# HGRN2 levels: one product per level for both directions, current keys in one buffer, four PSUM banks in rotation

## The chip, the core and the metric

One core of one Trainium2 chip runs the whole program. The metric is the device time of one execution in microseconds (us). TensorE is called PE in the rows (its weight loads PEld), VectorE DVE, ScalarE ACT, GpSimd POOL.

## What is computed

The program is a two-layer hybrid backbone over 384 tokens (128 context, 256 latent). In each layer a token mixer has three branches; the change touches only the HGRN2 branch, a gated linear recurrence that runs forward and backward, with 4 heads of 128 key and 128 value channels. Cut to what matters, the reference for one direction is:

```python
q, k, logf = [a.reshape(bsz, n, t, h, dk) for a in (q, k, logf)]   # t = 16 tokens a chunk
b = jnp.cumsum(logf, axis=2)
e = b[:, :, :, None] - b[:, :, None, :]
e = jnp.where(_causal(t)[:, :, None, None], e, -jnp.inf)
att = jnp.einsum('bnthk,bnshk,bntshk->bntsh', q, k, jnp.exp(e))
o = jnp.einsum('bntsh,bnshv->bnthv', att, v)
contrib = jnp.einsum('bnshk,bnshv->bnhkv', k * jnp.exp(b_last[:, :, None] - b), v)
s_in, s_fin = _state_scan(jnp.exp(b_last)[..., None], contrib, s0)
o = o + jnp.einsum('bnthk,bnhkv->bnthv', q * jnp.exp(b), s_in)
```

and both directions are added: `y_f + flip(y_b)`, the backward one on flipped inputs with its own keys and decays.

## The kernel before

Tokens lie in the free dimension, 3 tiles of 128. The kernel doesn't use chunks of 16. The decay between a question at t and a key at s is a product of per-channel factors, so the 128x128 matrix `att` of a tile and head is built by levels h = 1, 2, 4, ... 64 (`LEVELS`). At level h the tokens are cut into pairs of neighbouring blocks of h tokens; forward, questions of the second block meet keys of the first; backward, the other way round. `qa` holds the questions of both directions times the decay from the block's edge, `kk` the keys times theirs, and `fd` the decay of a whole block (in its first place of each block). Each is 2 directions x 4 heads x 384 tokens, so one direction has 1536 elements in a partition.

`hgrn` on PE issues, for each of 14 pairs (level, direction) in `HG_LEVELS`, one matmul for each tile and head (12, fp32, each two records in the trace), with all 128 keys as weights and the 64 asking columns as moving data (line 831). Pair j writes banks 6 and 7 or 4 and 5 in turn. `hgrn` on DVE answers each pair with: questions times block decay (line 1863, 768 elements), keys times block decay (line 1864, 768), a `copy_predicated` (line 1872) that takes the wanted part of the product from PSUM into `att`, and after the second direction of a level the block decays' own product (line 1879, 1536 elements at h = 1, halving each level). The semaphore `hg_u` counts updates, `hg_c` emptied products, `hg_m` products. The product of pair j waits for `hg_u` of `max(j + 1, 2)` and `hg_c` of `max(3, j + 2)`: it needs the updates up to pair j - 2, not those of pair j - 1.

Between the products PE runs parts of the big input projections (`fill(l, "hg", slot)`): `SLOTS["hg"]` gives a weight to each of 18 slots, one ahead of the products, 14 behind a product each, 3 around the states, and `Plan.slots` deals the parts out by them. A part is one unit of 128x1024 fp32 weights. SP loads it (`raw`), ACT rounds it to fp32r (`whi`, line 1141), POOL subtracts to get the rest (`wlo`, line 597), and PE multiplies three times (hi x hi, hi x lo, lo x hi). There are 6 sets of buffers, and ACT rounds 4 units ahead.

Before this stage, in phase `hd`, ACT writes tanh of the forget gates of head and direction into `kk`, and `hgrn_in` on DVE makes `fd` (line 1828) and `kk` (line 1829) from it, 8 times each, then the questions.

Of the kernel before, what the change touches and what calls it, by code (L numbers as in the profile page):

```python
# [116 lines left out]
SLOTS = {"hg": (10,) * 15 + (8,) * 3, "n0": (40, 72, 10, 6), "ml": (1,) * 8, "nm": (4, 1, 1), "si": (1,) * 6,  # L117
# [21 lines left out]
for _name, _w in (("bmod", 72), ("ln", 48), ("normg", 12), ("convw", 18), ("convb", 6), ("row", 4),  # L139
# [7 lines left out]
         "gate_t": 44, "gated": 44, "hg_c": 17, "hg_i": 1, "hg_k": 4, "hg_m": 17, "hg_p": 4, "hg_s": 4, "hg_t": 4,  # L147
         "hg_u": 16, "ln_acc": 6, "ln_bc": 6, "ln_mean": 3, "ln_out": 24, "ln_rs": 3, "ln_s": 21, "ln_sq": 24, "ln_std": 3,
# [7 lines left out]
HG_LEVELS = tuple((h, d) for h in LEVELS for d in range(2))  # L156
HG_STATES = ((0, 1), (1, 2), (0, 0), (1, 0))
assert len(SLOTS["hg"]) == len(HG_LEVELS) + 4


def build(nc, ins, outs):
    ctx = ExitStack()
    with ctx:
# [21 lines left out]
        hmask = sb("hmask", [P, 2, len(LEVELS), P // 2], U8)  # L185
# [40 lines left out]
        (pos, hmask_in), _ = region(arena, ("pos", [P, KC, NL_TOK]), ("hmask_in", [P, 2, len(LEVELS), P // 2]))  # L226
# [20 lines left out]
        kT = (kT0, kT1)  # L247
        sil = [att[:, n, :, :].rearrange("p a b -> p (a b)") for n in range(2)]
# [32 lines left out]
        ps = [banks8[:, i, :] for i in range(8)]  # L281

# [334 lines left out]
        def _(pe):  # L617
# [194 lines left out]
            def hgrn(l):  # L812
# [47 lines left out]

                pe.wait_ge(hg_u, 2 + len(HG_LEVELS) + passed(hg_u))
                pe.wait_ge(hg_c, 3 + len(HG_LEVELS) + passed(hg_c))
# [271 lines left out]
        def _(act):  # L1134
# [354 lines left out]
            for l in range(L):  # L1489
# [12 lines left out]
                for item, part, ends in my().parts["hd"]:  # L1502
# [13 lines left out]
                    elif what == "hf":  # L1516
                        d, h = b // NH, b % NH

                        def body(n, bank):
                            return af(kk[:, d, h, :], bank[:, 0:T], ACT.Tanh, scale=0.5)  # L1520
# [880 lines left out]
```

## Time and profile before

| | us |
|---|---|
| median of 3 runs | 2505.63 (2503.87 to 2509.98) |
| span of the profiled execution | 2502.2 |
| median less span | 3.4 |
| HGRN2 levels, layer 0, on PE | 501.96 to 604.36 |
| HGRN2 levels, layer 1, on PE | 1723.36 to 1819.31 |

The span goes from the first to the last instruction of one profiled execution; the profile gives no other time for that execution, so its own time is its span. The stage of the change is 198.4 us long over both layers. In the rows "x24" is a count, a bracket behind a row is the idle time ahead of it and what ended it.

### The profile page before, as it was taken

The page shows a single profiled execution, that of the slowest core. Times are in us where ns is not written, and L with a number is a line of the kernel's source. Part 1 is how long each engine was busy: PE and PEld are TensorE (multiplying, and loading weights), DVE is VectorE, ACT ScalarE, POOL GpSimd, SP SyncE. Part 2 cuts the span into 40 slices and gives each one's busy share as a digit, 9 for nine tenths or more (in the row PEclk, how much of TensorE's full clock was granted, in tenths as well). Part 3 has the DMA queues.
Part 4 walks back from the last instruction along what each step waited for, and adds up shares of the span by engine and source line. Part 5 has one row for each costly group of instructions (what it writes and reads, how often), then busy time and mean ns, then how long its engine had stood idle before and what let it go on. Part 6 is the DMA issues. An engine that isn't in the chain of part 4 may idle for free.

```text
span 2502.2 us, 35186 instructions
## 1 busy us (share of the span) xinstructions
PE 2350.6 (94%) x13306; PEld 2177.1 (87%) x13306; DVE 1170.4 (47%) x1730; ACT 998.8 (40%) x1512; POOL 1432.5 (57%) x604
## 2 busy tenths in 40 slices
PE   5999998999989998999999999999998998999997
PEld 2899998889877888999989999887988778989997
DVE  4343317475563366544234342383647436654422
ACT  5434336322544543532254333543243444352322
POOL 4777655545455665655548775464443656555552
PEclk8999999999999999999999999999999999999998
DMA  6444433333334333333335443342232433333332
GB/s 245 160 160 160 146 124 135 113 104 123 114 123 133 127 129 123 121 126 124 123 123 171 162 169 125 116 142 99 86 117 85 151 113 103 113 133 127 125 116 72
DMA packets 95590, 322.88 MB, mean 129 GB/s; under 512 B 11104, under 2 KB 17504, under 8 KB 95200
## 3 DMA queue, kind: packets, MB, share of 16 engines
q1 hardware_dynamic: 88128, 312.02, 36.4%
q10 hardware_dynamic: 7328, 8.97, 1.1%
q8 instruction: 97, 1.59, 0.2%
q14 instruction: 37, 0.30, 0.0%
HBM read 316.75 MB, written 4.20 MB: 128 GB/s over the span
## 4 chain that ended last, share of the span: by engine, by line
PE 46%; issue 23%; POOL 22%; DVE 5%; ACT 2%; DMA 1%; POOLq 0%; SPq 0%; ACTq 0%; DVEq 0%
POOL wlo L597 22%; PE ps L630 11%; PE ps L632 10%; PE ps L631 10%; PE ps L639 2%; PE ps L831 1%; PE ps L779 1%; PE ps L780 1%; PE ps L781 1%; PE ps L1065 1%; PE ps L1066 1%; PE ps L1067 1%; PE ps L646 1%; ACT whi L1141 1%; PE ps L915 1%
## 5 line engine op out<-in xcount | busy, mean ns | idle before, releaser
L597 POOL TENSOR_TENSOR wlo<-raw,whi 128x1024 fp32r<-128x1024 f32 (+2 forms) x600 | 1432.3, 2400 | 1032.2 <-ACT whi L1141 1007.5
L1141 ACT CAST whi<-raw 128x1024 fp32r<-128x1024 f32 (+1 forms) x600 | 617.7, 1038 | 890.8 <-DMA raw<-in_w_f 422.7
L630 PE MATMUL ps<-h_hi,whi 128*128 128x384 f32 x2176 | 746.4, 343 | 13.6 <-POOL wlo L597 6.8
L632 PE MATMUL ps<-h_hi,wlo 128*128 128x384 f32 x2176 | 734.3, 337 | 0.0
L631 PE MATMUL ps<-h_lo,whi 128*128 128x384 f32 x2176 | 734.1, 337 | 0.0
L630 PEld LDWEIGHTS ps<-h_hi,whi 128*128 128x128 f32 x2176 | 413.9, 190 | 31.5 <-issue 9.6
L631 PEld LDWEIGHTS ps<-h_lo,whi 128*128 128x128 f32 x2176 | 414.0, 190 | 5.4 <-issue 0.8
L632 PEld LDWEIGHTS ps<-h_hi,wlo 128*128 128x128 f32 x2176 | 413.4, 190 | 0.0
L630 PE MATMUL ps<-act_hi,whi 128*128 128x384 f32 x704 | 238.4, 339 | 3.0 <-DVE vb L1691 2.5
L632 PE MATMUL ps<-act_hi,wlo 128*128 128x384 f32 x704 | 237.9, 338 | 0.0
L631 PE MATMUL ps<-act_lo,whi 128*128 128x384 f32 x704 | 237.8, 338 | 0.0
L1688 DVE SCALAR_TENSOR_TENSOR sb<-tb,ps 128x384 f32<-128x384 f32 x88 | 48.7, 554 | 254.7 <-ACT tb L1231 254.6
L1695 DVE CAST act_hi<-vb 128x384 fp32r<-128x384 f32 (+1 forms) x88 | 153.0, 1739 | 7.8 <-DVE vb L1691 6.1
L639 PE MATMUL ps<-whi,cond_s 128*4 128x512 f32 x288 | 123.2, 428 | 34.2 <-POOL wlo L597 27.0
L630 PEld LDWEIGHTS ps<-act_hi,whi 128*128 128x128 f32 x704 | 132.7, 189 | 3.7 <-issue 3.7
L631 PEld LDWEIGHTS ps<-act_lo,whi 128*128 128x128 f32 x704 | 132.8, 189 | 0.0
L632 PEld LDWEIGHTS ps<-act_hi,wlo 128*128 128x128 f32 x704 | 132.8, 189 | 0.0
L1691 DVE SCALAR_TENSOR_TENSOR vb<-sb,ps 128x384 f32<-128x384 f32 x88 | 48.8, 554 | 175.9 <-PE ps L632 174.0
L639 PE MATMUL ps<-wlo,cond_s 128*4 128x512 f32 x288 | 116.9, 406 | 0.0
L1758 DVE SCALAR_TENSOR_TENSOR x<-ps,mod,x 128x128 f32<-128x128 f32 x96 | 35.5, 413 | 164.7 <-PE ps L632 164.3
L779 PE MATMUL ps<-whi,h_hi 128*128 128x512 f32 x240 | 96.1, 400 | 0.8 <-issue 0.8
L780 PE MATMUL ps<-whi,h_lo 128*128 128x512 f32 x240 | 94.9, 395 | 0.0
(291 smaller groups left out, 2875.2 us busy)
## 6 DMA issues: line engine op xcount, KB each, us to landing
raw<-in_w_f SPq DMA_DIRECT2D x232, 512.0 KB, 3.2
raw<-in_w_in SPq DMA_DIRECT2D x216, 512.0 KB, 3.2
raw<-in_w_down SPq DMA_DIRECT2D x64, 512.0 KB, 3.2
raw<-in_w_down SPq DMA_DIRECT2D x32, 384.0 KB, 2.9
raw<-in_w_branch SPq DMA_DIRECT2D x24, 512.0 KB, 3.2
raw<-in_w_mod SPq DMA_DIRECT2D x16, 512.0 KB, 5.2
raw<-in_w_out SPq DMA_DIRECT2D x16, 512.0 KB, 3.2
x<-in_x ACTq DMA_DIRECT2D x1, 1536.0 KB, 6.5
```

The lines of the kernel that those rows point to most:

```text
L597: nc.gpsimd.tensor_tensor(wlo[s][:, 0:w], raw[s][:, 0:w], whi[s][:, 0:w].bitcast(F32), ALU.subtract).then_inc(w_split, 1)
L630: mm(out, hi_, xh[:, xc, :], start=start and n == 0, stop=False)
L631: mm(out, hi_, xl[:, xc, :], start=False, stop=False)
L632: last = mm(out, lo_, xh[:, xc, :], start=False, stop=stop and n == len(chunks) - 1)
L639: last = mm(bank[0:4, :], cond_s[:, 2 * m + c, :], w[s][:, c * MIX:(c + 1) * MIX], start=(m == 0 and c == 0 and w is whi), stop=(m == 3 an ...
L779: mm(out, xh, wh, start=(c == 0), stop=False)
L780: mm(out, xl, wh, start=False, stop=False)
L1141: act.copy(whi[s][:, 0:w], raw[s][:, 0:w]).then_inc(w_hi, 1)
L1688: step(stt(sbf[jj][:, :], tb[jj][:, :], 1.0, ps[2 * jj][:, 0:T], ALU.add, ALU.mult))
L1691: stt(vb[jj][:, :], sbf[jj][:, :], 0.5, ps[2 * jj + 1][:, 0:T], ALU.mult, ALU.mult).then_inc(gated, 1)
L1695: step(cp(act_hi[:, at_f, :], vb[jj][:, :].unsqueeze(1)))
L1758: last = stt(x[:, n, a:b_], bank[:, a:b_], mod[:, col + n, gi:gi + 1], x[:, n, a:b_], ALU.mult, ALU.add)
```

## The change

There are now 7 products instead of 14. At level h, a single buffer (`kk`, direction 0) holds the *current* keys: the forward key where a token lies in a first block, the backward key where it lies in a second one. The moving data is taken alternately from both directions of `qa` (`asks_by_half`), so all 128 columns ask, each in its direction. From one level to the next half of the tokens change direction: the keys that turn are exchanged between the two buffers of `kk` by way of a free region (`spare`, in `y_hg`), and all that need it get their block decay. ACT and `hgrn_in` write the first placement by parity of the token (`by_parity`). Each of the three tiles' products has a bank of its own out of 4 in rotation (`level_bank`), and is emptied by its own `copy_predicated` of 512 elements. The product of level j waits for all updates of level j - 1, and its tile t for the emptying of the product four banks back. The slots are 11, those behind products with double weight.

```diff
-SLOTS = {"hg": (10,) * 15 + (8,) * 3, ...
+SLOTS = {"hg": (10,) + (20,) * 7 + (8,) * 3, ...
...
+        def level_bank(j, t):
+            return ps[4 + (NT * j + t) % 4]
+        def by_half(tensor, offset, turn_, h, inner, pair_step=1):
+            return bass.AP(tensor, offset, [[2 * DIR, P], [2 * h * pair_step, DIR // (2 * h * pair_step)], [turn_, 2],
+                                            [inner, h]])
+        def asks_by_half(h, at_, n):
+            return bass.AP(qa, DIR + at_, [[2 * DIR, P], [2 * h, n // (2 * h)], [h - DIR, 2], [1, h]])
+        def by_parity(d, h):
+            return bass.AP(kk, d * DIR + h * T, [[2 * DIR, P], [2, T // 2], [(1 - 2 * d) * DIR + 1, 2]])
...
-                for j, (h, d) in enumerate(HG_LEVELS):
-                    pe.wait_ge(hg_u, max(j + 1, 2) + passed(hg_u))
-                    pe.wait_ge(hg_c, max(3, j + 2) + passed(hg_c))
+                for j, h in enumerate(LEVELS):
+                    pe.wait_ge(hg_u, j + 2 + passed(hg_u))
                     for t in range(NT):
+                        pe.wait_ge(hg_c, NT + max(0, NT * j + t - 3) + passed(hg_c))
                         for g in range(NH):
-                            n = t * NH + g
-                            bank = (6, 4)[j % 2] + n // 8
-                            asks = qa[:, d, g, cols(t)].rearrange("p (b two h) -> p b two h", two=2, h=h)
-                            last = mm(ps[bank][:, n % 8 * 64:n % 8 * 64 + 64], kk[:, d, g, cols(t)],
-                                      asks[:, :, 1 - d, :], start=True, stop=True)
+                            last = mm(level_bank(j, t)[:, g * P:(g + 1) * P], kk[:, 0, g, cols(t)],
+                                      asks_by_half(h, g * T + t * P, P), start=True, stop=True)
                     last.then_inc(hg_m, 1)
                     fill(l, "hg", 1 + j)
...
-                        ts(fd[:, d, h, :], kk[:, d, h, :], om[:, b:b + 1], lbp[:, b:b + 1], ALU.mult, ALU.add)
-                        ts(kk[:, d, h, :], kk[:, d, h, :], nom[:, b:b + 1], om[:, b:b + 1], ALU.mult,
-                           ALU.add).then_inc(post, 1)
+                        mine = by_parity(d, h)
+                        ts(fd[:, d, h, :].rearrange("p (a b) -> p a b", b=2), mine, om[:, b:b + 1], lbp[:, b:b + 1],
+                           ALU.mult, ALU.add)
+                        ts(mine, mine, nom[:, b:b + 1], om[:, b:b + 1], ALU.mult, ALU.add).then_inc(post, 1)
...
+                for j, h in enumerate(LEVELS):
+                    if j:
+                        step.done()
+                    step(cp(spare(h), turned_keys_of(h, 1)))
+                    dve.wait_ge(hg_m, NT + j + 1 + passed(hg_m))
+                    step.done()
+                    asks, kept = asks_by_half(h, 0, DIR), kept_keys(h)
+                    step(tt(turned_keys_of(h, 1), turned_keys_of(h, 0), turned_decays(h), ALU.mult))
+                    tt(asks, asks, asked_decays(h), ALU.mult)
+                    step.done()
+                    cp(turned_keys_of(h, 0), spare(h))
+                    tt(kept, kept, kept_decays(h), ALU.mult).then_inc(hg_u, 1)
+                    if j == 0:
+                        dve.wait_ge(hg_c, NT + passed(hg_c))
+                    for t in range(NT):
+                        nc.vector.copy_predicated(
+                            att[:, t, :, :], hmask[:, j:j + 1, :].to_broadcast([P, NH, P]),
+                            level_bank(j, t).rearrange("p (g s) -> p g s", s=P)).then_inc(hg_c, 1)
+                    dve.wait_ge(hg_u, 2 + j + 1 + passed(hg_u))
+                    both = halves(fd[:, :, :, :].rearrange("p d g t -> p (d g t)"), h)
+                    step(tt(both[:, :, 0, 0:1], both[:, :, 0, 0:1], both[:, :, 1, 0:1], ALU.mult))
```

PE at the first products of layer 0, before: two products (kk as weights, qa as moving data, 12 matmuls each) with the first slot, one unit of the modulation weights, between them.

```order
L831 MATMUL ps<-qa,kk 128x64 [waits hg_c,hg_u]
L831 MATMUL ps<-qa,kk 128x64 x11
L639 MATMUL ps<-whi_59,cond_s 4x512 [waits w_split,evac]
L639 MATMUL ps<-wlo_65,cond_s 4x512
L639 MATMUL ps<-whi_59,cond_s 4x512
L639 MATMUL ps<-wlo_65,cond_s 4x512
L831 MATMUL ps<-qa,kk 128x64 [waits hg_c,hg_u]
L831 MATMUL ps<-qa,kk 128x64 x11
```

The same place in the changed kernel (lines 873, 684 and 824 are 831, 639 and 779 of before):

```order
L873 MATMUL ps<-qa,kk 128x128 [waits hg_c,hg_u]
L873 MATMUL ps<-qa,kk 128x128 x3
L873 MATMUL ps<-qa,kk 128x128 [waits hg_c]
L873 MATMUL ps<-qa,kk 128x128 x3
L873 MATMUL ps<-qa,kk 128x128 [waits hg_c]
L873 MATMUL ps<-qa,kk 128x128 x3
L684 MATMUL ps<-whi_59,cond_s 4x512 [waits w_split,evac]
L684 MATMUL ps<-wlo_65,cond_s 4x512
L684 MATMUL ps<-whi_59,cond_s 4x512
L684 MATMUL ps<-wlo_65,cond_s 4x512
L824 MATMUL ps<-whi_60,h_hi 128x512 [waits w_split]
```

The second product is gone; the next one stands behind this unit and two more of 18 matmuls each. The two layers' slots behind the seven products hold now, in units (mod is a modulation unit of 4 matmuls, turn 4 small ones, mv and mo units of 18, mq and mk units of 24): layer 0: mod+2 mv; mod+2 mo; mod+mo+mod; mo+turn+mq; 4 mod+mq+turn+mq; 2 mod+mq; 2 mod+mk+turn+mk. Layer 1: mv+mod+mv; mv+mod+mo; mo+mod+mo; mod+mo; turn+2 mq; 2 mq; 2 mk.

DVE at the first level of layer 0, before (both directions of h = 1):

```order
L1863 TENSOR_TENSOR qa<-qa,fd 128x768 [waits dve_step,hg_m]
L1864 TENSOR_TENSOR kk<-kk,fd 128x768
L1872 COPY_PREDICATED att<-hmask,ps 128x768 [waits hg_c]
L1863 TENSOR_TENSOR qa<-qa,fd 128x768 [waits hg_m]
L1864 TENSOR_TENSOR kk<-kk,fd 128x768
L1872 COPY_PREDICATED att<-hmask,ps 128x768
L1879 TENSOR_TENSOR fd<-fd 128x1536 [waits hg_u]
```

and in the changed kernel:

```order
L1902 COPY y_hg<-kk 128x768
L1906 TENSOR_TENSOR kk<-kk,fd 128x384x2 [waits dve_step,hg_m]
L1907 TENSOR_TENSOR qa<-qa,fd 128x768x2
L1909 COPY kk<-y_hg 128x384x2 [waits dve_step]
L1910 TENSOR_TENSOR kk<-kk,fd 128x384x2
L1914 COPY_PREDICATED att<-hmask,ps 128x512 [waits hg_c]
L1914 COPY_PREDICATED att<-hmask,ps 128x512 x2
L1919 TENSOR_TENSOR fd<-fd 128x1536 [waits hg_u]
```

The multiplications cover the same 3072 elements, in three instructions for four; two copies of 768 elements came in, and `hg_u`, for which the next product waits, is raised once, behind line 1910.

## Rows read from the trace of the kernel before

**Rows 1.** The page: span, and busy time of each engine.

```profile
span 2502.2 us, 35186 instructions
PE 2350.6 (94%) x13306; PEld 2177.1 (87%) x13306; DVE 1170.4 (47%) x1730; ACT 998.8 (40%) x1512; POOL 1432.5 (57%) x604
```

**Rows 2.** The page: the chain that ended last, by engine.

```profile
PE 46%; issue 23%; POOL 22%; DVE 5%; ACT 2%; DMA 1%; POOLq 0%; SPq 0%; ACTq 0%; DVEq 0%
```

**Rows 3.** Line 831, the level products: who waited for them (us, times).

```profile
  DVE qa L1863: 59.6, 21
```

**Rows 4.** Timeline of PE, layer 1: start, us, instructions.

```profile
1805.62 2.79 PE L831 MATMUL ps<-qa,kk 128*128 128x64 f32 x24
1808.21 0.42 PE L630 MATMUL ps<-h_hi,whi 128*128 128x384 f32 x1
...
1812.46 2.79 PE L831 MATMUL ps<-qa,kk 128*128 128x64 f32 x24
```

**Rows 5.** Timeline of PE, layer 0, twelve fp32 matmuls with 128 moving columns.

```profile
605.24 2.84 PE L868 MATMUL ps<-v,att 128*128 128x128 f32 x24
607.91 1.95 PE L857 MATMUL ps<-hs,qa 128*128 128x128 f32 x16
```

**Rows 6.** Timeline of PE, layer 0, the work between products.

```profile
508.19 0.48 PE L779 MATMUL ps<-whi,h_hi 128*128 128x512 f32 x1
...
516.44 2.79 PE L831 MATMUL ps<-qa,kk 128*128 128x64 f32 x24
519.04 0.43 PE L639 MATMUL ps<-whi,cond_s 128*4 128x512 f32 x1
...
520.00 2.79 PE L831 MATMUL ps<-qa,kk 128*128 128x64 f32 x24
...
551.65 1.05 PE L646 MATMUL ps<-pick,modrow 4*128 4x2 f32 x8
```

**Rows 7.** Busy time by engine in the level stages of both layers.

```profile
501.00:605.00 104.00, 102.32 (x667) 91.06 (x667) 74.51 (x50) 29.75 (x41) 59.37 (x23) 1.00 0.34 118
1722.00:1820.00 98.00, 97.13 (x642) 89.79 (x641) 65.40 (x51) 21.48 (x30) 39.58 (x16) 1.00 0.25 89
```

The columns are stretch, length, PE, PEld, DVE, ACT, POOL, granted clock, DMA share, GB/s.

**Rows 8.** DVE's groups by form, layer 0, 501 to 605: busy us, mean ns.

```profile
L1864 DVE TENSOR_TENSOR kk<-kk,fd 128x768 f32<-128x768 f32 x14 | 26.4, 1887 | 0.0
L1863 DVE TENSOR_TENSOR qa<-qa,fd 128x768 f32<-128x768 f32 x14 | 22.6, 1613 | 28.2 <-PE ps L831 28.1
```

**Rows 9.** The same of layer 1, 1722 to 1820.

```profile
L1863 DVE TENSOR_TENSOR qa<-qa,fd 128x768 f32<-128x768 f32 x14 | 24.6, 1757 | 31.7 <-PE ps L831 31.6
L1864 DVE TENSOR_TENSOR kk<-kk,fd 128x768 f32<-128x768 f32 x14 | 17.6, 1259 | 0.0
```

**Rows 10.** Timeline of DVE, layer 0, single instructions.

```profile
499.41 0.69 DVE L1854 TENSOR_TENSOR att<-ps,ident 128x512 f32<-128x512 f32 x1 [13.57 <-PE ps L820]
506.93 1.87 DVE L1872 COPY_PREDICATED att<-hmask,ps 128x768 f32<-128x768 uint8 x1
509.50 0.94 DVE L1864 TENSOR_TENSOR kk<-kk,fd 128x768 f32<-128x768 f32 x1
519.27 3.16 DVE L1863 TENSOR_TENSOR qa<-qa,fd 128x768 f32<-128x768 f32 x1 [5.45 <-PE ps L831]
541.10 0.94 DVE L1864 TENSOR_TENSOR kk<-kk,fd 128x768 f32<-128x768 f32 x1
541.97 0.97 DVE L1872 COPY_PREDICATED att<-hmask,ps 128x768 f32<-128x768 uint8 x1
```

**Rows 11.** Timelines of POOL, ACT and DVE in phase hd, layer 0.

```profile
453.65 14.24 POOL L597 TENSOR_TENSOR wlo<-raw,whi 128x1024 fp32r<-128x1024 f32 x5 [8.04 <-ACT whi L1141]
...
451.76 0.49 ACT L1525 ACTIVATE q<-ps 128x384 f32<-128x384 f32 x1 [8.90 <-DVE q L1835]
465.74 1.56 ACT L1531 COPY v<-ps 128x512 f32<-128x512 f32 x3 [3.66 <-PE ps L781]
...
441.71 0.47 DVE L1828 TENSOR_SCALAR fd<-kk,om,lbp 128x384 f32<-128x384 f32 x1
```

More of the change, by code:

```diff
@@ L155 @@
 LEVELS = (1, 2, 4, 8, 16, 32, 64)
-HG_LEVELS = tuple((h, d) for h in LEVELS for d in range(2))
 HG_STATES = ((0, 1), (1, 2), (0, 0), (1, 0))
-assert len(SLOTS["hg"]) == len(HG_LEVELS) + 4
+assert len(SLOTS["hg"]) == len(LEVELS) + 4
 def build(nc, ins, outs):
@@ L859, in inter @@
                     return last
-                pe.wait_ge(hg_u, 2 + len(HG_LEVELS) + passed(hg_u))
-                pe.wait_ge(hg_c, 3 + len(HG_LEVELS) + passed(hg_c))
+                pe.wait_ge(hg_u, 2 + len(LEVELS) + passed(hg_u))
+                pe.wait_ge(hg_c, NT + NT * len(LEVELS) + passed(hg_c))
                 clear("hg", 2, 3)
@@ L1519, in body @@
                         def body(n, bank):
-                            return af(kk[:, d, h, :], bank[:, 0:T], ACT.Tanh, scale=0.5)
+                            return af(by_parity(d, h), bank[:, 0:T].rearrange("p (a b) -> p a b", b=2), ACT.Tanh,
+                                      scale=0.5)
                     elif what == "hq":
@@ L1855, in hgrn @@
                        ident[:, :].unsqueeze(1).to_broadcast([P, NH, P]), ALU.mult).then_inc(hg_c, 1)
-                for j, (h, d) in enumerate(HG_LEVELS):
-                    dve.wait_ge(hg_m, 3 + j + 1 + passed(hg_m))
-                    if d == 0:
+                for j, h in enumerate(LEVELS):
+                    if j:
                         step.done()
-                    qh, kh, fh = (halves(flat(a, d), h) for a in (qa, kk, fd))
-                    nb = NH * T // (2 * h)
-                    whole = lambda two: fh[:, :, two, 0:1].to_broadcast([P, nb, h])
-                    tt(qh[:, :, 1 - d, :], qh[:, :, 1 - d, :], whole(d), ALU.mult)
-                    tt(kh[:, :, d, :], kh[:, :, d, :], whole(1 - d), ALU.mult).then_inc(hg_u, 1)
-                    lev = LEVELS.index(h)
-                    first = (6, 4)[j % 2]
-                    dst = att[:, :, :, :].rearrange("p t g s -> p (t g) s").rearrange(
-                        "p n (b two h) -> p n b two h", two=2, h=h)[:, :, :, 1 - d, :]
-                    got = banks8[:, first:first + 2, :].rearrange("p a b -> p (a b)")[:, 0:NT * NH * 64]
-                    if j == 0:
-                        dve.wait_ge(hg_c, 3 + passed(hg_c))
-                    nc.vector.copy_predicated(
-                        dst, hmask[:, d, lev:lev + 1, :].to_broadcast([P, NT * NH, 64]).rearrange(
-                            "p n (b h) -> p n b h", h=h),
-                        got.rearrange("p (n b h) -> p n b h", n=NT * NH, h=h)).then_inc(hg_c, 1)
-                    if d == 1:
-                        dve.wait_ge(hg_u, 2 + j + 1 + passed(hg_u))
-                        both = halves(fd[:, :, :, :].rearrange("p d g t -> p (d g t)"), h)
-                        step(tt(both[:, :, 0, 0:1], both[:, :, 0, 0:1], both[:, :, 1, 0:1], ALU.mult))
@@ L2249, in constants @@
     neg = np.stack([np.where(s <= t, 0.0, NEG), np.where(s >= t, 0.0, NEG)], 1).astype(np.float32)
[L2250 to L2255 removed]
+    hm = np.stack([(s // (2 * h) == t // (2 * h)) & (s // h != t // h) for h in LEVELS], 1).astype(np.float32)
     keep = np.ones((P, NT, C1), np.float32)
```

39 lines of the change are left out of this document (26 added, 13 removed).

## The prediction

> **What bounds the kernel now.** I read the page first, then the chain, then what surrounds the level products. TensorE is busy for 2350.6 of 2502.2 us, GpSimd for 57% and VectorE for 47% [rows 1]. The chain that ended last is almost all TensorE's: 46% are its matmuls, 23% issue, and GpSimd's 22% are splits that it runs beside them; VectorE has 5% [rows 2]. So what TensorE does not have to do is worth its full price, as long as nobody is late for it. In the level stages that holds too: TensorE is busy 102.3 of 104 us in layer 0 and 97.1 of 98 in layer 1 [rows 7]. Nobody keeps the products waiting there. It is VectorE that waits for them, 59.6 us in 21 places [rows 3]. The reader should keep one thing from rows 7: VectorE is busy 74.5 and 65.4 us of these windows, so it is the second engine by a margin of only 30 us a layer.
>
> **What is removed.** A product of one direction, with what it costs the matmuls around it, is read as a step: from one product's start to the next is 1812.46 - 1805.62 = 6.84 us, with one unit of 24 matmuls between them; that unit takes 24 x 0.1735 = 4.16 us (the spacing of its kind), so a product is worth 2.68 us [rows 4]. Fourteen a layer are 37.5 us. The new product has 128 moving columns and not 64. Twelve fp32 matmuls with 128 columns stand in the trace already: start to next start 607.91 - 605.24 = 2.67 us [rows 5], against 1808.21 - 1805.62 = 2.59 for 64 columns [rows 4]. The width is nearly free, because the 24 weight loads of 128 columns pace both. So a new product is worth 2.76 us, seven are 19.3, and TensorE saves 18.2 us a layer, **36.4 us** in both. At h = 1 the moving columns now jump between two buffers at each column, which no row shows; between 0 and one doubled product a layer (2.7 us) I take 0, because the weight load paces the stream.
>
> **What is added on VectorE.** Free of contention, 768 elements of a multiplication take 0.94 us, 0.87 from start to start (541.10 to 541.97) [rows 10]. The new level has two of these and one of 1536 (1.67). A copy inside SBUF has one source; 384 elements of a one-source instruction take 0.47 us [rows 11], so 768 lie between 0.47 and 0.94, and I take 0.6, twice. Emptying: three pieces of 512 out of PSUM at about 0.63 (0.69 for such a multiplication, 0.97 for 768 of the predicated copy) are 1.9; the 1.87 us that it took at the two smallest levels [rows 10] goes, since the target is contiguous now. With 0.4 for waits inside the engine a level costs 6.9 us, 4.3 of them between the end of the product and `hg_u` (turned keys, questions, copy back, kept keys), 2.6 behind it, and then the block decays (1.7, 0.9, 0.5, 0.3 and so on, 3.7 a layer). At h = 1 the operands hop from buffer to buffer with every element. Bounds: nothing, or the factor of two that small runs cost the predicated copy (1.87 against 0.97), which would be 3.3 us; I take 2. That is 54 us a layer, where the same reckoning gives 44 before.
>
> The microarchitecture page of the Trainium skill (Vector Engine (DVE) Microarchitecture Reference, section Measured stream behaviour on trn2) says that a port keeps its rate only for runs of at least two adjacent words, and gives 1.98 ns a column where all three operands hop. By it, as an estimate, the 3072 elements of the first level would take about 2.8 us more, where I take 2. The trace speaks half against it: at h = 1 the keys of before lie two words apart, and 509.50 shows 0.94 us, the same as at h = 4 [rows 10].
>
> **Contention.** An SBUF multiplication on VectorE takes either 0.94 us or up to 3.16 [rows 10], and GpSimd's splits explain it: in layer 0 with 23 splits in the window, line 1863 and 1864 took 49.0 us for 28 x 0.94 = 26.3, 22.7 us of waiting; in layer 1 with 16 splits 42.2 us, 15.9 of waiting [rows 7 to 9]. That is 0.99 us a split both times. A free instruction waits for at most one split, 3.16 - 0.94 = 2.2 us. There were 35 instructions a layer that could wait (28 and 7 of line 1879); there will be 42, closer together. 0.99 x 42 / 28 = **1.5 us a split**. Bounds: 1.25 (0.99 x 35/28, no growth) and 2.2 (each split catches one in full).
>
> **The sum by level.** Behind a product TensorE has its slot, then it needs `hg_u` of that level. A unit of 18 is 4.1 us (8.25 for two with the edge), a modulation unit 0.95, a turn 1.0 [rows 6], a unit of 24 is 4.2 [rows 4]. The slots behind the seven products are thus 9.1, 9.1, 6.0, 9.4, 13.4, 6.1, 11.4 us in layer 0 and 9.1, 9.1, 9.1, 5.1, 9.5, 8.4, 8.4 in layer 1, with 24 and 17 splits (3, 3, 3, 2, 6, 3, 4 and 3, 3, 3, 2, 2, 2, 2). VectorE needs behind the end of each product 4.3 us plus its share of waits, 60% of the level's, and is late itself where the tail of the level before (2.6 + decays + 40%) outlasts the next product of 2.76. Layer 0: level 1 ends its chain at 9.0, the slot at 9.1, no stall; the tail ends at 15.1, when the next product has long ended at 11.9; the second chain ends at 22.1, the slot at 21.0: 1.1 us. Going on like this the third stalls 3.5 (slot 6.0), the fourth and fifth nothing, the sixth 0.9, and ahead of the `att` products, which need the last emptying too, 2.5. Sum 8.0. Layer 1: 1.1, 0.4, 3.1 (slot 5.1), 0.8: 5.4. Together **13.4 us** given back. At 1.25 us a split it is about 8; with no contention it is 0, for 54 us of free work lie under 81 (layer 0: 64.5 + 6 x 2.76) and 75 us of TensorE. At 2.2 it is 106 against 81 and 91 against 75, 40 us in all.
>
> In phase hd the 16 `TENSOR_SCALAR` of a layer (0.47 us) read or write hopping elements. Cost 0 to 0.4 each, 0 to 6 us. What hides it: ACT's wait for `q` (8.90 us, until 451.76) grows with it, and so the splits behind it start later; the first of them begins at 453.65 and takes 2.85 (14.24 / 5), TensorE needs it 4.1 us before 465.74, at 461.6: slack 5.1 us [rows 11]. VectorE itself then idles 13.57 us before line 1854 [rows 10]. I take 0; without cover it is up to 1 us a layer at 6 us, and the whole cost where the slack is smaller than read.
>
> Net: 36.4 - 13.4 = 23.0 us, against the profiled span 2502.2 -> 2479.2. The median of the runs is 3.4 us above that span; 2505.6 - 23.0 = **2482.6 us**.
>
> **The rivals.**
> *VectorE never keeps TensorE waiting* (stalls up to 5 us in all): 2469 to 2474. For it: 54 us of free work a layer, and slots of 9 us over chains of 4.3. Against: slots 6.0 and 5.1 and the contention in rows 8. Chance 0.22.
> *VectorE becomes the bound throughout.* Its 42 instructions meet GpSimd's splits each in full; at 1.8 us a split or more stalls are 24 to 36 us: 2493 to 2505, with little or nothing left. For it: the 3.16 us rows. Against: 0.99 a split in both layers. Chance 0.16.
> *Slower.* The same lock with one mechanism more: each split catches one instruction in full, 2.2 us, in both layers. From about 2.05 us a split the loss passes the 36.4 saved, at 2.2 it is 40: 2509; with the hopping at its upper end 2515. Chance 0.03.
> *Hopping at its upper ends* (the page's rule above, applied by mechanism: the first placement by parity and level one at twice the time). The first level's chain grows by 1.3 more, phase hd by 6 with 1 uncovered, and a doubled product: about 5 us a layer, 2493. Nothing in the trace shows it, 509.50 speaks against. Chance 0.14. This is the microarchitecture page's rule of the Trainium skill, section Measured stream behaviour on trn2.
> *The forecast*, stalls of 6 to 22 us: 2475 to 2492, chance 0.45.
>
> **How the numbers follow.** The range for 8 in 10 drops most of the third rival's upper half and the lowest edge: 2470 to 2499. About 0.3%, 7.5 us, is what a measurement can tell from no change here. Faster by more than that (below 2498) is the forecast, the first rival, nearly all of the hopping one and half of the second: 0.88. Within 0.3%: 0.09. Slower: 0.03.
>
> **What would show it.** Line 873: 336 records (7 x 24 x 2) at about 0.11 us spacing with 128 columns, equal at all levels. Level stage on TensorE about 92 us in layer 0 and 83 in layer 1, not 102.4 and 96.0. Waits of line 873 on line 1910 or 1914, the longest behind slot 3 of layer 0 and slot 4 of layer 1. VectorE's busy time in the stage over 85%, 1.5 us a split over 0.94 us for 768 elements. In phase hd line 1872 near 0.47 us and no wait of TensorE for `wlo`. I am wrong if stalls pass 22 us, if the product is slower than 2.9 us, or if the saved time is lost behind the stage, in TensorE's waits for `wlo`.

## The result, and the profile after

The changed kernel takes 2499.6 us (median of 20 runs, 2486.1 to 2512.1), the kernel before 2506.9 beside it (20 runs). The ratio is 0.9966, with a 95% interval from 0.9952 to 0.9979: about 7 to 8.5 us faster, where the prediction had 23. The forecast of 2482.6 us missed, and 2499.6 lies just above its range of 2470 to 2499. The direction was right, the size about a third of what was said.

The page's span, its first line and its chain by engine answer to [rows 1, 2]:

```profile
span 2505.6 us, 34528 instructions
PE 2339.3 (93%) x12970; PEld 2160.3 (86%) x12970; DVE 1220.9 (49%) x1758; ACT 1004.5 (40%) x1512; POOL 1438.3 (57%) x604
PE 38%; issue 31%; POOL 25%; DVE 2%; ACT 2%; DMA 1%; POOLq 0%; SPq 0%; DVEq 0%; ACTq 0%
```

TensorE has 336 matmuls fewer and is busy 11.3 us less; VectorE is busy 50 us more. The chain gives VectorE less than before, 2% for 5%, although the level stages will show TensorE waiting for it; so the reader should not look for the cause there. This one execution's span is 3.4 us longer than that of before, while the medians say 7.3 us less: the 20 times of one kernel lie up to 14 us (before) and 26 us (changed) apart. So what follows measures stages. They repeat better, 100.6 and 87.2 us here against 100.9 and 87.1 in the kernel with tanh written adjacently, whose edit does not touch them; behind a long wait, though, a stage can shift by almost 1 us. Totals are left to the medians.

The level stage runs from the first level product to the first transposition behind the last level. Windows of exactly these stretches in the changed kernel answer to [rows 7] (length, PE, PEld, DVE, ACT, POOL, granted clock, DMA share, GB/s):

```profile
507.66:608.29 100.63, 89.82 (x493) 76.43 (x494) 85.10 (x63) 29.32 (x39) 63.40 (x22) 0.93 0.36 120
1732.57:1819.81 87.24, 81.29 (x462) 72.81 (x463) 76.83 (x63) 21.10 (x28) 41.44 (x15) 0.98 0.29 97
```

The same stretches took 102.40 and 95.95 us before (501.96 to 604.36, 1723.36 to 1819.31). So 10.5 us are won in the stages, 1.8 in layer 0 and 8.7 in layer 1; forecast were 92 and 83 us. TensorE now idles 10.8 us in layer 0. The timeline of PE shows where; these are the products of layer 0, answering to [rows 4, 6]:

```profile
507.66 4.22 PE L873 MATMUL ps<-qa,kk 128*128 128x128 f32 x24 [0.88 <-DVE att L1897]
511.58 0.53 PE L684 MATMUL ps<-whi,cond_s 128*4 128x512 f32 x1
...
536.42 4.28 PE L873 MATMUL ps<-qa,kk 128*128 128x128 f32 x24 [3.45 <-DVE kk L1910]
...
575.95 2.84 PE L873 MATMUL ps<-qa,kk 128*128 128x128 f32 x24
578.55 0.47 PE L684 MATMUL ps<-whi,cond_s 128*4 128x512 f32 x1
...
591.30 5.49 PE L873 MATMUL ps<-qa,kk 128*128 128x128 f32 x24 [6.46 <-DVE kk L1910]
596.44 0.77 PE L684 MATMUL ps<-whi,cond_s 128*4 128x512 f32 x1
```

The reader is to see three things. An undisturbed product takes 578.55 - 575.95 = 2.60 us to the next instruction; the 2.76 of the prediction also holds what a product costs the work around it. The third and the seventh wait for the kept keys (L1910), 3.45 and 6.46 us; in layer 1 the fourth and the fifth do, 3.79 and 1.23 us: 14.9 us in four waits. And three products are slow by themselves: the first (3.92 us to the next instruction), and those right behind a long wait, 4.04 and 5.14 us.

VectorE's timeline ahead of the 6.46 us wait, and GpSimd's beside it, answer to [rows 10]:

```profile
578.83 2.90 DVE L1906 TENSOR_TENSOR kk<-kk,fd 128x768 f32<-128x768 f32 x1 [0.18 <-PE ps L873]
581.66 3.94 DVE L1907 TENSOR_TENSOR qa<-qa,fd 128x1536 f32<-128x1536 f32 x1
585.52 2.70 DVE L1909 COPY kk<-y_hg 128x768 f32<-128x768 f32 x1
588.15 3.09 DVE L1910 TENSOR_TENSOR kk<-kk,fd 128x768 f32<-128x768 f32 x1
591.16 1.95 DVE L1914 COPY_PREDICATED att<-hmask,ps 128x512 f32<-128x512 uint8 x3
```

```profile
523.58 18.68 POOL L642 TENSOR_TENSOR wlo<-raw,whi 128x1024 fp32r<-128x1024 f32 x6 [12.20 <-ACT whi L1183]
...
560.76 32.70 POOL L642 TENSOR_TENSOR wlo<-raw,whi 128x1024 fp32r<-128x1024 f32 x11 [1.82 <-ACT whi L1183]
```

GpSimd's splits come in trains here, six and eleven without a pause. Trains are not new: the timeline of GpSimd before has one of four and one of five at about the same places.

```profile
519.22 11.60 POOL L597 TENSOR_TENSOR wlo<-raw,whi 128x1024 fp32r<-128x1024 f32 x4 [13.90 <-ACT whi L1141]
...
558.60 13.14 POOL L597 TENSOR_TENSOR wlo<-raw,whi 128x1024 fp32r<-128x1024 f32 x5 [2.28 <-ACT whi L1141]
```

Inside a train of the changed kernel each of the four instructions between the product and `hg_u` takes 1.9 to 2.2 us more than it does alone: 2.90 for 0.96, 3.94 for 1.75, 2.70 for 0.55, 3.09 for 0.95. The chain is 12.4 us long, and 4.0 where no split runs (542.78 to 546.75). From the product's end (578.55) to the next product it is 12.7 us. A slot of 9.1 us in such a train leaves a wait of about 3.4 us, a slot of 6.1 one of 6.5. The copy waits as long as the multiplications do, while the emptying out of PSUM (three pieces, 1.95 us) is not touched. The splits suffer too: 18.68 / 6 = 3.1 us each, against 2.35 alone.

### The profile page after: what moved, and what is told of

Read it like the earlier page. It is cut to its first block, busy times and chain, and to the rows that moved or that the text cites. A ratio compares the mean times of both kernels' runs of the same rounds, so it can differ in the third digit from the quotient of the medians.

```text
span 2505.6 us, 34528 instructions
## 1 busy us (share of the span) xinstructions
PE 2339.3 (93%) x12970; PEld 2160.3 (86%) x12970; DVE 1220.9 (49%) x1758; ACT 1004.5 (40%) x1512; POOL 1438.3 (57%) x604
## 4 chain that ended last, share of the span: by engine, by line
PE 38%; issue 31%; POOL 25%; DVE 2%; ACT 2%; DMA 1%; POOLq 0%; SPq 0%; DVEq 0%; ACTq 0%
POOL wlo L642 25%; PE ps L675 12%; PE ps L677 11%; PE ps L676 11%; PE ps L684 2%; ACT x L1258 1%; PE ps L691 1%; DMA raw<-in_w_f 0%; PE ps L1107 0%; PE ps L1108 0%; PE ps L1109 0%; DMA pick<-in_pick 0%; ACT whi L1183 0%; PE ps L713 0%; DVE x L1706 0%
## 5 line engine op out<-in xcount | busy, mean ns | idle before, releaser
L1740 DVE TENSOR_TENSOR act_lo<-vb,act_hi 128x384 fp32r<-128x384 f32 (+1 forms) x88 | 165.0, 1875 | 6.6
L1738 DVE CAST act_hi<-vb 128x384 fp32r<-128x384 f32 (+1 forms) x88 | 103.8, 1180 | 7.8 <-DVE vb L1734 6.1
```

What stands on the lines that cost most here:

```text
L1738: step(cp(act_hi[:, at_f, :], vb[jj][:, :].unsqueeze(1)))
L1740: tt(act_lo[:, at_f, :], vb[jj][:, :].unsqueeze(1), act_hi[:, at_f, :].bitcast(F32), ALU.subtract).then_inc(act_done, 1)
```

## The experiments

Every kernel is the changed one with a single edit, but the last two. Four of them leave something out, so that their output is not the reference's: half of the questions at h = 1, most of the low parts of the weights (twice), and the copies. Beside each stood runs of the kernel before; a ratio is to those. "Stages" are the two level stages as defined above, and "waits" the waits of level products for L1910 or its like. The stage of layer 1 holds one unit more (24 matmuls, about 4.2 us) in the kernels with even slots and with three edits; see there.

| kernel | median, us | ratio to before, 95% | stages, us | waits, us |
|---|---|---|---|---|
| before | 2506.9 | 1 | 102.4 + 96.0 | 0 |
| changed | 2499.6 | 0.9966 (0.9952 to 0.9979) | 100.6 + 87.2 | 14.9 |
| adjacent questions at h = 1 | 2494.3 | 0.9949 (0.9929 to 0.9969) | 98.4 + 86.8 | 15.0 |
| tanh written adjacently | 2495.8 | 0.9963 (0.9946 to 0.9981) | 100.9 + 87.1 | 14.9 |
| splits cut down | 2477.7 | 0.9893 (0.9867 to 0.9920) | 84.6 + 80.0 | 0 |
| matmuls in the waits | 2502.1 | 0.9977 (0.9961 to 0.9994) | 97.9 + 85.9 | 6.1 |
| even slots | 2493.2 | 0.9937 (0.9914 to 0.9960) | 97.1 + 86.1 | 7.8 |
| turned keys made early | 2494.4 | 0.9933 (0.9909 to 0.9958) | 100.7 + 84.4 | 12.3 |
| no copies | 2488.8 | 0.9916 (0.9892 to 0.9940) | 97.4 + 81.9 | 8.2 |
| three edits together | 2491.4 | 0.9929 (0.9911 to 0.9946) | 98.1 + 84.8 | 4.7 |
| before, splits cut down | 2503.6 | 0.9988 (0.9964 to 1.0012) | 101.4 + 95.9 | 0 |

**GpSimd's splits cut down.** For the units between the level products GpSimd subtracts 128 of 1024 columns (0.46 us in place of 2.35), and TensorE reads the high parts where it would read these low parts; TensorE's work is the same.

```diff
+                def light(i, k):
+                    pool.wait_ge(w_hi, glob(l, i(1) + (k + 1)))
+                    low(in_set(k), P)
```

> The changed kernel, but for the units that POOL splits while the level stages run (24 in layer 0, 17 in layer 1) it subtracts only 128 of 1024 columns, and PE multiplies hi weights in place of lo ones there: PE's work keeps its size, the values lose their low part. POOL's work of 2.4 us a unit falls to some 0.4. Theory L (the stalls of 10 and 5 us come from DVE instructions that wait for POOL's): DVE's 768-element multiplications take 0.95 us nearly all, 1536 elements 1.75, no wait of the level products for line 1910 over 0.5 us, the stages fall from 100.6 and 87.2 us to about 85 and 79, total 2475 to 2485. Rival D (DVE's own work and the chain through it are too long for the short slots whatever POOL does): at least half of the 15 us of waits stays.

It is the largest of all: every wait of a product for VectorE is gone, and the stages lose 16.0 and 7.2 us, 23.2 together, where the medians (22 us, four runs) and the ratios (18 us) agree in size. PE's timeline at the products that had waited or followed a wait:

```profile
535.10 2.84 PE L889 MATMUL ps<-qa,kk 128*128 128x128 f32 x24
...
580.50 2.84 PE L889 MATMUL ps<-qa,kk 128*128 128x128 f32 x24
```

So what hangs on GpSimd is 23.2 us, not the 14.9 that stand in the waits. Some 1.2 of it is not VectorE's: the wait for `wlo` in layer 0 (0.76 us), which before had too, is gone as well. VectorE's busy time in the stages of this kernel, layer 0 and 1 (the number ahead of `(x63)`):

```profile
509.92:594.54 84.62, 84.62 (x492) 72.86 (x493) 53.77 (x63) 29.18 (x39) 12.47 (x22) 1.00 0.43 143
1707.06:1787.10 80.04, 79.11 (x462) 71.35 (x463) 53.71 (x63) 21.12 (x28) 9.59 (x15) 1.00 0.32 106
```

Against 85.10 and 76.83 us in the changed kernel, with the same 63 instructions, that is 31.3 us for 22 splits and 23.1 for 15: 1.4 and 1.5 us a split on the mean, though an instruction that meets one pays about 2.2.

**Matmuls in the waits.** TensorE runs 12, 24 and 12 idle matmuls ahead of the third and seventh product of layer 0 and the fourth of layer 1. They fill most of the waits, and what they write is overwritten by the product.

```diff
+                    spin = {(0, 2): 12, (0, 6): 24, (1, 3): 12}.get((l, j), 0)
+                    if spin:
+                        pe.wait_ge(hg_c, NT * j + passed(hg_c))
+                    for n in range(spin):
+                        mm(level_bank(j, 0)[:, 0:P], ident[:, :], mean_w[:, :], start=True, stop=True)
```

> The changed kernel with matmuls of no use (constants into a bank that the next product overwrites) put where TensorE stalled: 12 ahead of the third product and 24 ahead of the seventh in layer 0, 12 ahead of the fourth in layer 1 (0.11 us a record, 2.7, 5.3 and 2.7 us), against waits of 3.45, 6.46 and 3.79. Results unchanged. Theory G (a stall costs again behind it, because the granted clock falls to its lower level: the seventh product took 5.1 us from start to next and not 2.6, in a stretch with granted clock 0.64): the products behind these fillings take 2.7 us, the granted clock stays at 1.00, the stages lose 1.5 + 2.9 + 1.7 = about 6 us and the kernel is 3 to 6 us faster. Rival W (products behind a wait are slow because VectorE empties their banks one by one and TensorE waits for each): they stay at 4 to 5 us, the kernel is the same or slower by the fillings that outlast the stall.

The products start when they did (28.79 us behind the first product for the third, 28.76 in the changed kernel; 83.70 and 83.64 for the seventh), but run at full speed. That also answers rival W: the banks are emptied as before, and the products are not slow.

```profile
588.75 5.19 PE L873 MATMUL ps<-mean_w,ident 128*128 128x128 f32 x45
595.07 2.94 PE L878 MATMUL ps<-qa,kk 128*128 128x128 f32 x24 [1.13 <-DVE kk L1915]
597.77 0.48 PE L684 MATMUL ps<-whi,cond_s 128*4 128x512 f32 x1
```

595.07 to 597.77 is 2.70 us, where the changed kernel takes 5.14. The granted clock is the reason. The windows around the wait, changed kernel first, then this one:

```profile
580.00:590.00 10.00, 4.83 (x27) 4.31 (x25) 10.00 (x4) 3.16 (x4) 10.00 (x4) 0.85 0.46 157
590.00:600.00 10.00, 8.70 (x40) 7.31 (x41) 7.31 (x10) 1.04 (x2) 3.47 (x2) 0.64 0.09 26
```

```profile
585.00:595.00 10.00, 8.94 (x69) 8.75 (x67) 10.00 (x5) 2.37 (x3) 10.00 (x4) 1.00 0.42 148
595.00:605.00 10.00, 9.93 (x65) 8.58 (x65) 9.19 (x14) 2.02 (x3) 5.02 (x2) 1.00 0.32 107
```

TensorE had idled 6.46 us, and 0.64 of full speed over ten microseconds means that it ran part of them at 1.2 and not 2.4 GHz. Over the three places the products take 5.4 us less with the fillers (4.04, 5.14 and 4.33 against 2.70 each), and the stages 4.1 us (100.6 + 87.2 against 97.9 + 85.9), where 6 were expected. The other 1.3 go into a new wait, 1.53 us ahead of the fourth product of layer 0, which the slow clock had hidden. The sizes vary with the execution: behind the same three waits the kernel with adjacent questions takes 4.33, 4.58 and 5.13 us. In the total it does not show: the run's ratio, 0.9977, overlaps that of the changed kernel, so the 4.1 us rest on the stages alone.

**Even slots.** The list of units per slot is replaced by ends written out for each layer.

```diff
+HG_ENDS = ((2, 5, 8, 12, 18, 21, 26, 29, 30, 31, 31), (1, 4, 7, 10, 14, 16, 18, 20, 21, 21, 21))
...
+                        fill = [here[a:b] for a, b in zip((0,) + ends_[:-1], ends_)]
```

> The two layers' units are dealt out again so that the slots behind the seven products are nearly even: 9.1, 9.1, 10.1, 9.0, 9.4, 8.0, 9.4 us in layer 0 and 9.1, 9.1, 9.1, 10.2, 8.4, 8.4, 8.4 in layer 1, where the changed kernel has 6.0 and 6.1, and 5.1. Theory A, mine of the prediction: a stall is a slot that is shorter than VectorE's chain. Then the wait ahead of the seventh product of layer 0 (6.46 us) falls by 2 to 4 us, that ahead of the fifth of layer 1 (1.23) is gone, and the two level stages (100.6 and 87.2 us) lose 4 to 7 us together. Theory B: a stall is a stretch in which GpSimd splits without a pause (18.7 us with 6 splits, 32.7 with 11), and each split holds up one instruction of VectorE by 2.2 us, wherever the slots end. The waits of 3.45 and 3.79 us stand behind slots of 9.1 us already, which speaks for B. By B the stalls move, their sum stays 12 to 16 us, and the stages lose 0 to 2 us. Total 2494 by A, 2499 by B.

The third product still waits 3.44 us behind its slot of 9.1. In layer 0 the waits are 3.44, 2.35, 0.35, 1.21 for `wlo` and a new one of 2.73 ahead of the transpositions: 10.1 us, where the changed kernel has 10.7 with its `wlo` wait. Their sum stays, as theory B said, though the stage is 3.5 us shorter: only one product behind a wait is slow (4.05 us). In layer 1 theory A fits: the slot of 5.1 us is longer now, 5.0 us of waits become 1.6, and no product is slow. The stage gains only 1.1 us there, because it holds a unit more, 486 matmul records for the 462 of the changed kernel:

```profile
1725.10:1811.24 86.14, 83.57 (x486) 75.31 (x487) 73.36 (x63) 22.44 (x30) 44.77 (x16) 1.00 0.32 104
```

That unit is missing behind the levels. Counted from the first level product to the first modulation matmul behind the states, where both kernels have done the same work, it is 127.6 and 112.3 us against 129.8 and 116.4: 2.2 and 4.1 us are won, 6.2 together, and the medians say 6.4. So the edit is worth more than its stages show. Neither theory had all of it.

**Turned keys made early.** VectorE makes the next turned keys into the spare region while the product runs; three instructions and not four stand between product and `hg_u`. The copy of the kept ones moves behind `hg_u`.

```diff
-                    step(cp(spare(h), turned_keys_of(h, 1)))
+                    step(tt(spare(h), turned_keys_of(h, 0), turned_decays(h), ALU.mult))
                     dve.wait_ge(hg_m, NT + j + 1 + passed(hg_m))
...
-                    step(tt(turned_keys_of(h, 1), turned_keys_of(h, 0), turned_decays(h), ALU.mult))
+                    step(cp(turned_keys_of(h, 0), turned_keys_of(h, 1)))
                     tt(asks, asks, asked_decays(h), ALU.mult)
-                    cp(turned_keys_of(h, 0), spare(h))
                     tt(kept, kept, kept_decays(h), ALU.mult).then_inc(hg_u, 1)
...
+                        step(cp(*late_copy))
```

> VectorE makes the next turned keys into the spare buffer while the product still runs, copies them over behind it, and moves the copy of the kept ones behind hg_u: three instructions and not four between the end of the product and hg_u, the same seven in a level. Theory A (the chain between the product and hg_u sets the stall): each of the four waits is shorter by one instruction, 0.9 us free and 3.1 contended; the stages lose 6 to 9 us with the clock that falls behind a wait. Theory B (VectorE's whole round under GpSimd's splits sets it, 17.7 us from one kept-keys product to the next in the contended levels of layer 0): only VectorE's own wait for the product (1.12 us, 0.18, 2.66) is filled; the waits fall by 1 us each, the stages lose 2 to 4 us. Total 2491 by A, 2496 by B.

The third product's wait falls from 3.45 to 0.43 us, as A says, and then the fourth waits 5.84 behind its slot of 6.0, where it had not waited at all:

```profile
534.84 2.94 PE L873 MATMUL ps<-qa,kk 128*128 128x128 f32 x24 [0.43 <-DVE kk L1908]
...
549.54 5.01 PE L873 MATMUL ps<-qa,kk 128*128 128x128 f32 x24 [5.84 <-DVE kk L1908]
...
593.16 5.38 PE L873 MATMUL ps<-qa,kk 128*128 128x128 f32 x24 [3.85 <-DVE kk L1908]
```

Layer 0 has 10.1 us of waits and the same stage as the changed kernel, 100.7 us; layer 1 gains 2.8. That is B: in layer 0 the round of VectorE, not its chain behind the product, sets how many microseconds are lost. Ahead of the fourth product VectorE begins its chain only 6.7 us after the third has ended (544.25 against 537.54), as it is still busy with the round before.

**No copies.** Both copies of the turned keys are left out.

```diff
-                    step(cp(spare(h), turned_keys_of(h, 1)))
-                    cp(turned_keys_of(h, 0), spare(h))
```

> Both copies of the turned keys are left out in every level (the keys of the second chunk are then wrong): VectorE has two instructions fewer in a round, 1.1 us free of contention and 5.3 us where GpSimd splits beside them (L1902 and L1909 took 8.0 and 10.4 us for seven in layer 0). Theory B, VectorE's round with one split caught by each instruction: the contended rounds of 17.7 us fall to about 12.4, just over the 11.7 of a slot and a product, so the waits of 3.45, 6.46, 3.79 and 1.23 us fall to 0 to 2 in all, and with the clock the stages go from 187.9 us together to 168 to 172 (164.7 where GpSimd's splits were cut down). Total 2481 to 2484. If the copies were hidden and the asks at h = 1 or the product itself set the pace, the stages lose under 4 us.

The stages lose 8.5 us, to 179.4: far more than nothing, and half of what was expected. The expectation took the mean round; but three contended instructions behind the product are still 2.87 + 3.95 + 3.16 = 10.0 us, and the slots of 6.0 and 6.1 us stay too short for them:

```profile
522.00 2.87 DVE L1905 TENSOR_TENSOR kk<-kk,fd 128x768 f32<-128x768 f32 x1 [2.28 <-PE ps L873]
524.80 3.95 DVE L1906 TENSOR_TENSOR qa<-qa,fd 128x1536 f32<-128x1536 f32 x1
528.67 3.16 DVE L1908 TENSOR_TENSOR kk<-kk,fd 128x768 f32<-128x768 f32 x1
```

Together with the early keys this fits one reading, which no run tests by itself: neither slot nor round alone sets a wait, but the later of two times, the chain behind the product under the split train, and the round.

**The splits cut down in the kernel before**, by the same edit.

> The kernel before, with GpSimd's splits cut down in the same way as in the run on the changed kernel: for the units between the level products it subtracts 128 of the 1024 columns, and TensorE takes the high parts where those low parts would stand (the output is not the reference's). Theory B: nobody waited for VectorE in the stages of before, so cutting the splits brings before nothing there: 102 and 95 to 96 us, less the one wait of 0.8 us for the low parts; total 2504 to 2508. The changed kernel with the same cut stood at 84.6 and 80.0 us, so the change is worth 33 to 34 us in the stages where GpSimd is out of the way, and that is the price of the prediction (36.4) less the hopping of the first level. If the cut splits free anything else, a queue or TensorE's own reads, the stages of before get shorter by over 3 us each, and the 23 us that the cut brought the changed kernel aren't all VectorE's.

```profile
508.59:609.96 101.37, 101.37 (x660) 90.47 (x661) 47.25 (x49) 29.13 (x39) 10.89 (x22) 1.00 0.36 120
1723.11:1819.02 95.91, 95.91 (x630) 88.85 (x631) 47.17 (x49) 20.89 (x28) 7.44 (x15) 1.00 0.26 88
```

These are windows of exactly its level stages. VectorE is busy 47 us in each, where it had 74.5 and 65.4 in windows a little longer [rows 7], and nobody gains by it: TensorE is busy all the time, the stages stay at 101.4 and 95.9 us, and the time is no different from before (the interval spans 1). The cut therefore frees little else: 1.0 us in layer 0, most of it the wait of 0.80 us for `wlo`. The difference of the two cut kernels is what the change is worth where GpSimd is out of the way: 16.75 + 15.87 = 32.6 us in the stages. The 36.4 of the prediction, less 3.0 for the first products (below) and 0.9 for a new wait for `va` in layer 1, is 32.5.

**Adjacent questions at h = 1.** The first level product reads its moving columns from one direction of `qa`.

```diff
-                                      asks_by_half(h, g * T + t * P, P), start=True, stop=True)
+                                      qa[:, 1, g, cols(t)] if h == 1 else asks_by_half(h, g * T + t * P, P),
```

> The changed kernel, but at h = 1 the 128 moving columns are read one after another from the backward questions alone (so the first level's product isn't the reference's); 14 instructions of PE read other addresses, all else stays. Theory H (column hops cost TensorE): the first product of a layer, 3.92 us from its start to the next matmul in the changed kernel (507.66 to 511.58), falls to that of the later levels, 2.6; the second (2.79) stays; level stages shorter by 1.3 us each, about 2.6 us in all. Rival C (the first product is slow because TensorE had waited before it, or because of its three waits): it stays at 3.9, since neither is touched.

```profile
509.71 2.92 PE L873 MATMUL ps<-qa,kk 128*128 128x128 f32 x24 [0.88 <-DVE att L1898]
512.38 0.47 PE L684 MATMUL ps<-whi,cond_s 128*4 128x512 f32 x1
```

2.67 us in place of 3.92, in both layers. The stages lose 2.2 and 0.5 us, 2.7 together where 2.6 were expected; that the layers are unlike comes from the products behind the long waits (4.33, 4.58 and 5.13 us for 4.04, 5.14 and 4.33). A moving operand that changes buffer with every column does slow the product, by 1.25 us for 24 matmuls; the second level, which changes with every second column, takes 2.79, 0.2 us more than the later ones.

**Tanh written adjacently.** ACT writes phase hd's tanh without gaps, and VectorE places it by parity.

```diff
-                            return af(by_parity(d, h), bank[:, 0:T].rearrange("p (a b) -> p a b", b=2), ACT.Tanh,
-                                      scale=0.5)
+                            return af(fd[:, d, h, :], bank[:, 0:T], ACT.Tanh, scale=0.5)
```

> The changed kernel, but ACT writes the tanh of the forget gates contiguously (into fd), and DVE makes the keys by parity from there and the decays in place; same results. Theory A (ACT's strided write costs ACT 0.4 us a time, ACT is full between 398 and 416, so the evacuation of the modulation row comes late, TensorE waits 2.48 and not 1.76 us and then loses its clock): ACT 0.49 us and not 0.89 for these 16, TensorE's wait for the modulation row back at 1.8 us in both layers, 0.7 us a layer won, and 3 us more in a layer where the granted clock fell to 0.52 behind that wait (415 to 420). Rival N (that loss is chance of one execution and has nothing to do with ACT): the wait stays at 2.5 or the clock falls as often. Level stages unchanged at 100 and 87 us under both.

Changed kernel, a tanh ahead of the modulation row and TensorE's wait for the modulation row at the start of phase hd (its counterpart before was 1.76 us), then this kernel:

```profile
408.76 0.89 ACT L1562 ACTIVATE kk<-ps 128x384 f32<-128x384 f32 x1
...
413.04 1.83 PE L691 MATMUL ps<-pick,modrow 4*128 4x2 f32 x8 [2.48 <-ACT modrow L1406]
```

```profile
411.63 0.49 ACT L1562 ACTIVATE fd<-ps 128x384 f32<-128x384 f32 x1
...
415.51 1.02 PE L691 MATMUL ps<-pick,modrow 4*128 4x2 f32 x8 [0.18 <-ACT modrow L1406]
```

Two such tanh stand on ACT between the turn's wait for `wlo` and the copy to `modrow`, each 0.4 us longer than before. The 0.18 us is not the edit's work alone: TensorE had run at a granted clock of 0.66 from 410 to 415 us there and came late itself; in layer 1 the wait is 1.78. The clean measure is the time from the turn's `wlo` wait to the modulation row: 6.89 us in the changed kernel (406.15 to 413.04), 6.19 before and 6.18 here (409.33 to 415.51), so 0.7 us a layer; it is 6.9 in all seven kernels with the gapped write.

From the turn's `wlo` wait to the first level product it is 97.5 and 94.9 us before, 100.9 and 96.6 on the mean of seven kernels with the gapped write, 98.1 and 94.1 on the mean of the two with the adjacent one. That would make 2.7 us a layer, but the two executions with the adjacent write are themselves 2.9 us apart in layer 0 (96.7 and 99.6), and the lowest of the seven is 99.9. So 0.7 us a layer is shown, and the rest is not. The clock fell behind the wait in the changed kernel (0.52 from 415 to 420 us, 1.00 in before), but it fell in this kernel too. By the medians this one is 3.8 us faster than the changed kernel, inside what their intervals leave open.

**Three edits together**: adjacent tanh, even slots, turned keys early.

> Three edits together: tanh written contiguously, the even slots, and the turned keys made ahead of the product. From the single run on the tanh: the stretch from the modulation row to the first product loses 3.7 us in layer 0 and about 2 to 3 in layer 1. The level stages lose 4 to 10 us by theory A (slots and chain), 2 to 6 by theory B (only VectorE's own waits are filled). Total 2484 by A, 2490 by B; if the edits only push the stalls to other levels and the waits ahead of att, 2494.

2491.4 us: the interval 0.9911 to 0.9946 lies wholly below that of the changed kernel, so it beats it. Its product waits are 4.7 us, but the stages, 98.1 + 84.8 with the same unit more, are no better than with even slots alone (97.1 + 86.1): in layer 0 a wait of 5.03 us has formed ahead of the transpositions. VectorE is the bound there. It is busy 94.5 of the 102 us from 507 to 609:

```profile
507.00:609.00 102.00, 90.86 (x509) 77.58 (x510) 94.47 (x66) 30.76 (x41) 65.85 (x23) 0.96 0.37 124
```

## Why the prediction was wrong

*What bounds the kernel, and the price of a product*: right. Nobody waited for VectorE before, and with GpSimd out of the way the change gives 32.6 us in the stages.

*Hopping*: the product at h = 1 was taken at no cost and costs 1.5 us a layer with the second (3.92 + 2.79 against 2 x 2.60): 3.0 us. "The weight load paces the stream" holds for 128 adjacent columns and fails for hopping ones. VectorE's share was put at 2 us and is about 3: L1906, L1907 and L1910 take 1.63, 3.27 and 1.61 us at h = 1, and 0.96, 1.75 and 0.95 later, 2.9 us more. The Trainium skill gives 1.98 ns a column where all operands hop (Vector Engine (DVE) Microarchitecture Reference, section Measured stream behaviour on trn2), from which the prediction had estimated 2.8 us; the trace agrees. The row of before, 0.94 us at h = 1, was a poor guide: its keys stepped two words inside one buffer, and here they change buffer.

*The steps that failed: Contention and the sum by level.* "I take 1.5 us a split" was right on the mean, 1.4 and 1.5 measured. What failed is to spread it evenly, 60% of a level's share ahead of `hg_u`. GpSimd runs trains, and in a train every one of the four instructions of the chain meets a split: 8.4 us on a chain of 4.0 free, 12.4 where the sum had 7.0 (4.3 and 2.7 of contention). So the waits came elsewhere. The sum had 1.1 us behind the second slot of layer 0 and 3.45 came, 0.9 behind the sixth and 6.46 came, 3.5 behind the third and none came; in layer 1 it was 0.4 behind the third and 3.79 came, 3.1 behind the fourth and 1.23 came. The trains of four and five stood in GpSimd's timeline of before, and the sum did not use them. Why they are six and eleven long now no run isolates; with even slots the first is still six (18.66 us), so the grouping of units in the slots is not enough to explain it.

That the waits sum to 14.9 against 13.4 is chance. TensorE at full clock would have waited longer: with fillers in, VectorE keeps it 17.9 us later than with the splits cut (the third, fourth and seventh products of layer 0 by 3.6, 1.8 and 6.6 us, and layer 1 by 5.9). The Trainium skill has the mechanism (SBUF — State Buffer, section Who interferes with whom): the port pair that VectorE and GpSimd share is locked for a whole instruction, by a multiplication with two SBUF sources and by a copy that runs in a two-port mode, and the other engine waits. The trace agrees, with 2.70 us for a copy of 0.55.

*What was missing from the sum*: what a wait costs behind itself. The granted clock falls after long waits, 4.1 us in the two stages by the run with fillers.

*Phase hd*: the 16 `TENSOR_SCALAR` were looked at and found hidden, which held (0.52 and 0.66 us where no split runs, for 0.47, and no wait for `wlo` from it). ACT's strided write was not priced at all; it was in the diff, and takes 0.87 to 0.93 us for 0.49. It costs TensorE 0.7 us of waiting for `modrow` a layer; whether it costs more through the clock is not shown.

In the stages the forecast was 175.4 us (198.4 - 36.4 + 13.4) and 187.9 came. The 12.5 us are 17.9 - 13.4 = 4.5 of lateness, 4.1 of clock, 3.0 of first products and 0.9 of `va`. Outside, the stretch up to the first level product took another 5 us (3.4 and 1.7 by the means of seven executions, so less firm), of which 1.4 are shown to be ACT's write. 23 - 12.5 - 5 is 5.5, where 7.3 were measured.

Of the rivals, none came alone. VectorE as the bound, at 1.8 us a split throughout (chance 0.16, 2493 to 2505), has the measured time in its range, but its mechanism did not come: the mean is 1.4 to 1.5 us a split, and the splits catch it in full only in trains, such as those of the three long waits. Hopping at its upper ends (0.14, 2493) came in part: 1.5 us a layer in the products, where it allowed a doubled product of 2.7, and ACT's write in phase hd.

What stays open: whether the 1.25 us of the first product could be had back in a kernel that keeps the questions right, what makes GpSimd's trains as long as they are, what else phase hd lost, and why the kernel with early keys gains more by the medians (5.2 us) than its stages (2.8); its interval overlaps that of the changed kernel.

## What to carry to other kernels

When VectorE is second by a small margin and GpSimd runs beside it, do not spread a mean contention over the instructions. Look for where GpSimd will run without pauses, add one whole split (2.2 us here) to every instruction of the chain there, and compare that with the slot. The trains of the kernel before show where to look. Then add what follows a wait: a TensorE that idled over 3 us here ran the next 2.6 us of work in 4.0 to 5.2. And price every changed access pattern on every engine that issues it: here the hopping write of ACT and the hopping moving operand of TensorE were both visible in the diff.

## What the runs showed of the hardware

- A matmul's moving operand that alternates between two buffers at every column costs 1.25 us on 24 fp32 matmuls of 128 columns (3.92 against 2.67), at every second column 0.2.
- An activation of 384 elements out of PSUM takes 0.87 to 0.93 us when it writes alternating words of two buffers, and 0.49 when it writes adjacent ones. On VectorE such a write hurts less: 0.52 to 0.66 us for 0.47.
- In a train of splits each VectorE instruction with its sources in SBUF takes 1.9 to 2.2 us more, whatever its own length, and each split 0.75 us more (3.11 for 2.35); the two engines' times look as if they took turns. A copy out of PSUM takes no more (three pieces in 1.95 us).
- Idle matmuls during a wait keep the granted clock at 1.00; the products behind it take 5.4 us less, and 4.1 of these stay, as the next wait grows by the rest. Behind waits of 1.9 to 2.6 us both were seen: a product of 4.50 us behind 1.93, one of 2.70 behind 2.35.
